# 48 of 128 U tiles of a layer split into halves earlier, kept in DRAM, and loaded as halves

### What is the reference?

```python
q = (x @ w_pq).reshape(bsz, seq, PEER_HEADS, 2, PEER_KEY_DIM)
scores = jnp.einsum('bshcd,hcnd->bshcn', q, sub_keys)
top_v, top_i = lax.top_k(scores, PEER_TOPK)
...
best_v, best_pos = lax.top_k(cand, PEER_TOPK)
idx = jnp.take_along_axis(cand_idx, best_pos, axis=-1)
gate = jax.nn.softmax(best_v, axis=-1)
...
h = jax.nn.gelu(jnp.einsum('ted,td->te', expert_u[it], xt))
return jnp.einsum('te,ted->td', gt * h, expert_v[it])
```

### What was edited?

In the front of each layer 48 U tiles, those of groups 7 to 10, 16 to 19 and 25 to 28 of the 32 groups of four, are loaded into free parts of the work space, split by ScalarE and VectorE, and stored as f16 halves in DRAM. Eight stand beside the input projections, 8 beside the output projection of the mixer, 6 beside the memory's keys and values, 16 beside the memory's queries, 10 beside its output projection. In the U stage these tiles are loaded as halves, of the same 512 KB, straight into the buffers that TensorE reads; ScalarE and VectorE don't touch them. The two halves now stand in one buffer, `w16`. Semaphores are merged to find room for the new ones, and the first four gathers of V rows wait for the last sums over U rows.

```diff
+E_IN, E_OUT, E_KV, E_MQ, E_MO = 8, 8, 6, 16, 10
+E_SLOTS = 4
+def early_in(m, sp, a, layer, e):
+    if early_previous(e) is not None:
+        sp.wait_ge(m.early_low, early_previous(e) + 1)
+    sp.dma_start(early_buffers(m, e)[0], a.experts[layer, EARLY[e]]).then_inc(m.early_loaded[early_slot(e)], 16)
+def early_out(m, sp, e):
+    sp.wait_ge(m.early_low, e + 1)
+    sp.dma_start(m.halves[e].rearrange("p (z c) -> p z c", z=2), early_buffers(m, e)[1])\
+        .then_inc(m.early_stored[early_slot(e)], 16)
+def early_turn(m, sp, a, layer, e):
+    early_out(m, sp, e)
+    if e + E_SLOTS < N_EARLY:
+        early_in(m, sp, a, layer, e + E_SLOTS)
+def early_high(m, act, e):
+    whole, halves = early_buffers(m, e)
+    act.wait_ge(m.early_loaded[early_slot(e)], early_before(e) * 16 + 16)
+    if early_before(e):
+        act.wait_ge(m.early_stored[early_slot(e)], early_before(e) * 16)
+    m.nc.scalar.activation(halves[:, 0, :], whole, ACT.Copy, scale=WS).then_inc(m.early_high, 1)
+def early_low(m, dve, e):
+    whole, halves = early_buffers(m, e)
+    dve.wait_ge(m.early_high, e + 1)
+    m.nc.vector.scalar_tensor_tensor(halves[:, 1, :], whole, WS, halves[:, 0, :], ALU.mult, ALU.subtract)\
+        .then_inc(m.early_low, 1)
...
 # memory attention, ScalarE, beside the query projection
             split_high(m, act, (n + RING) // RING, n % RING)
+            for z in range(2):
+                early_high(m, act, E_FIRST_MQ + 2 * f + z)
...
 # memory attention, VectorE, in the residual of the output projection
             ln_dve_total(m, dve, m.ln_mem, step, f)
+            for e in (E_FIRST_MO + f,) if f < RING else range(E_FIRST_MO + 2 * f - RING, E_FIRST_MO + 2 * f - RING + 2):
+                if e < N_EARLY:
+                    early_low(m, dve, e)
...
+N_Q = 4
+EARLY_GROUPS = [R_PICK + tt * R_TOK + R_SEL + 1 + q for tt in range(ST_N) for q in range(N_Q)]
+EARLY = [g * RING + k for g in EARLY_GROUPS for k in range(RING)]
...
 # U stage, SyncE
-            load_tile(m, sp, a.experts[layer, j], R_0 + R_PQ + j // RING, j % RING)
+            p = j - (RING - 1)
+            if p in EARLY:
+                sp.wait_ge(m.tile_used, (R_0 + R_PQ) * RING + p + 1)
+                sp.dma_start(m.w16[:, p % RING, :, :], m.halves[EARLY.index(p)].rearrange("p (z c) -> p z c", z=2))\
+                    .then_inc(m.block_in[p % RING], 16)
+            if j not in EARLY:
+                load_tile(m, sp, a.experts[layer, j], ring_turn(j // RING), j % RING)
...
 # U stage, VectorE (ScalarE likewise)
         def slot(j):
-            split_low(m, dve, R_0 + R_PQ + 1 + j // RING, j % RING)
+            if j // RING + 1 not in EARLY_GROUPS:
+                split_low(m, dve, ring_turn(j // RING + 1), j % RING)
```

More of the change, by code:

```diff
@@ L82, in load_tile, with split_high @@
     sp.dma_start(m.wf[:, k, :], src).then_inc(m.loaded[k], 16)
-def split_high(m, act, r, k, slot=None):
+def split_high(m, act, r, k, slot=None, used=None):
     slot = k if slot is None else slot
     act.wait_ge(m.loaded[k], r * 16 + 16)
-    act.wait_ge(m.tile_used, r * RING + k + 1)
+    act.wait_ge(m.tile_used, (r if used is None else used) * RING + k + 1)
     m.nc.scalar.activation(m.wh[:, slot, :], m.wf[:, k, :], ACT.Copy, scale=WS).then_inc(m.high_done, 1)
@@ L104, in prefetched_sp, with early_slot, early_before, early_previous @@
         sp.sem_inc(m.loaded[k], 16)
+E_IN, E_OUT, E_KV, E_MQ, E_MO = 8, 8, 6, 16, 10
+E_FIRST_KV = E_IN + E_OUT
+E_FIRST_MQ = E_FIRST_KV + E_KV
+E_FIRST_MO = E_FIRST_MQ + E_MQ
+N_EARLY = E_FIRST_MO + E_MO
+E_SLOTS = 4
+def early_slot(e):
+    return e % 2 if e < E_IN else (e - E_IN) % E_SLOTS
+def early_before(e):
+    return sum(early_slot(i) == early_slot(e) for i in range(e))
+def early_previous(e):
+    return max((i for i in range(e) if early_slot(i) == early_slot(e)), default=None)
+def early_buffers(m, e):
+    s = early_slot(e)
+    whole = (7168, 8192)[s] if e < E_IN else 12288 + s * D
+    halves = (9216, 13312)[s] if e < E_IN else (16384, 17408, 18432, 21760)[s]
+    return (m.work[:, whole:whole + D],
+            m.work[:, halves:halves + D].bitcast(F16).rearrange("p (z c) -> p z c", z=2))
+def early_in(m, sp, a, layer, e):
[21 more added lines that the diff above has]
+        .then_inc(m.early_low, 1)
 def wait_tile(m, pe, r, k):
@@ L549, in sync @@
         for n in range(RING, T_MQ):
+            if E_IN + 2 > n - RING >= 2:
+                early_out(m, sp, n - RING - 2)
+            if n - RING < E_IN:
+                early_in(m, sp, a, layer, n - RING)
             load_tile(m, sp, a.proj[layer, n], n // RING, n % RING)
+            if n == RING + E_IN + 3:
+                for k in range(2):
+                    sp.wait_ge(m.early_stored[k], 16 * E_IN // 2)
+                sp.dma_start(qh[96:P, :, :], a.mask[:, 0:1, :].to_broadcast([32, MH, SEQ])).then_inc(m.weights, 16)
+            if n == N_IN + N_OUT - 1:
+                sp.wait_ge(m.ssm_y, 3)
+                sp.wait_ge(m.mla_y, 3)
+                for e in range(E_IN, E_IN + E_SLOTS):
+                    early_in(m, sp, a, layer, e)
+            if E_OUT >= n - (N_IN + N_OUT) >= 1:
+                early_turn(m, sp, a, layer, E_IN + n - (N_IN + N_OUT) - 1)
             if n == RING + 1:
@@ L556, in sync @@
                     sp.dma_start(flat, src[layer]).then_inc(m.weights, 16)
-                for z, dst in enumerate((qh, kh)):
-                    sp.dma_start(dst[96:P, :, :], a.mask[:, z:z + 1, :].to_broadcast([32, MH, SEQ]))\
-                        .then_inc(m.weights, 16)
+                sp.dma_start(kh[96:P, :, :], a.mask[:, 1:2, :].to_broadcast([32, MH, SEQ])).then_inc(m.weights, 16)
                 sp.dma_start(memf, a.mem.rearrange("(k p) t -> p k t", p=P)).then_inc(m.mem_in, 16)
@@ L830, in scalar @@
                 split_high(m, act, (n + RING) // RING, n % RING)
+            if n < E_IN:
+                early_high(m, act, n)
             if n <= 2:
@@ L943, in scalar @@
             split_high(m, act, n // RING, n % RING)
+            early_high(m, act, E_IN + f)
         def memory_tile(t):
@@ L971, in scalar @@
             memory_tile(t)
+            if t >= N_MK + N_MV - E_KV:
+                early_high(m, act, E_FIRST_KV + t - (N_MK + N_MV - E_KV))
     def gpsimd(pool):
@@ L1033, in vector @@
             split_low(m, dve, (n + RING) // RING, n % RING)
+            if n < E_IN:
+                early_low(m, dve, n)
             if n == T_KRS + 3:
@@ L1209, in vector @@
             low_tile(N_IN + RING + f)
+            early_low(m, dve, E_IN + f)
         ln_params(m, dve, m.ln_mix, par)
@@ L1230, in vector @@
             low_tile(n)
+            early_low(m, dve, E_FIRST_KV + n - (T_KV + 10 + KT // 2))
     return sync, tensor, scalar, gpsimd, vector
@@ L1269, in sync @@
             load_tile(m, sp, a.proj[layer, n], n // RING, n % RING)
+            if T_MO > n >= T_MO - E_KV:
+                early_turn(m, sp, a, layer, E_FIRST_KV + n - (T_MO - E_KV))
+            if n >= T_MO:
+                for z in range(2):
+                    early_turn(m, sp, a, layer, E_FIRST_MQ + 2 * (n - T_MO) + z)
         for n in range(T_PQ, T_PQ + SKIPPED):
@@ L1272, in sync @@
             sp.sem_inc(m.loaded[n % RING], 16)
+        for e in range(E_FIRST_MO, N_EARLY):
+            early_turn(m, sp, a, layer, e)
     def tensor(pe):
@@ L1376, in scalar @@
             split_high(m, act, n // RING, n % RING)
+            early_high(m, act, E_FIRST_MO + n - (T_MO + RING))
+        for e in range(E_FIRST_MO + RING, N_EARLY):
+            early_high(m, act, e)
         act.wait_ge(m.high_done, T_PQ)
@@ L1396, in vector @@
             split_low(m, dve, n // RING, n % RING)
+            for z in range(2):
+                early_low(m, dve, E_FIRST_MQ + 2 * (n - T_MQ - RING) + z)
         def low(h):
@@ L1470, with ring_turn @@
 CPH = CPT // (R_CHUNK * RING)
+SELECT_US = 2.3
+N_Q = 4
+EARLY_GROUPS = [R_PICK + tt * R_TOK + R_SEL + 1 + q for tt in range(ST_N) for q in range(N_Q)]
+EARLY = [g * RING + k for g in EARLY_GROUPS for k in range(RING)]
+assert len(EARLY) == N_EARLY
+R_V = R_0 + R_PQ + R_U - len(EARLY_GROUPS)
+def ring_turn(g):
+    return R_0 + R_PQ + g - sum(x < g for x in EARLY_GROUPS)
 def share(j):
@@ L1481, in other_work @@
         return 9.0
+    split = 0.0 if j // RING + 1 in EARLY_GROUPS else 1.3
     if j >= EB - R_LAST * RING:
-        return 1.3
+        return split
     at = (j - R_PICK * RING) % (R_TOK * RING)
     if at < R_SEL * RING:
-        return 1.3 + (len(share(at)) * 2.3 if j >= (R_PICK + R_TOK) * RING else 0.0)
+        return split + (len(share(at)) * SELECT_US if j >= (R_PICK + R_TOK) * RING else 0.0)
     if at < (R_SEL + 1) * RING:
-        return 3.4
+        return split + 2.1
     if at < (R_SEL + 2) * RING:
-        return 1.4
-    return 1.3 + CPH * 2.8
+        return split + 0.1
+    return split + CPH * 2.8
 def storing(j):
@@ L1590, in keep @@
                         .then_inc(done, 16)
```

(99 more changed lines are left out.)

10 lines of the change are left out of this document (5 added, 5 removed).

### Where does the old version spend its time?

How to read it: one execution, slowest core, us unless ns; L and a number is a source line. 1 busy time by engine, 2 the same in 40 slices (tenths; PEclk the granted TensorE clock), 3 DMA queues, 4 the chain that set the end, 5 groups by cost and what they waited for, 6 DMA issues and landing times. The chain is left out here.

```text
span 3742.9 us, 58433 instructions
## 1 busy us (share of the span) xinstructions
PE 3377.1 (90%) x20022; PEld 1965.5 (53%) x20022; DVE 2881.4 (77%) x5252; ACT 1497.4 (40%) x2010; POOL 1005.7 (27%) x742
## 2 busy tenths in 40 slices
PE   7899988989888899999888989889797979999996
PEld 3444644556454556666444446345464646566663
DVE  5766537888989768888847665488889897788887
ACT  4324423335353533333343244233353535333333
POOL 0510100151414124444324101002413141244443
PEclk9989998999999999999998999999999999999998
DMA  5001412496969699999640013126878696999995
GB/s 176 30 1 34 134 36 101 168 360 213 338 224 338 207 393 381 375 386 370 240 147 12 1 52 129 51 88 229 322 249 318 234 334 221 390 376 382 382 367 197
DMA packets 386932, 840.93 MB, mean 225 GB/s; under 512 B 33376, under 2 KB 232032, under 8 KB 386016
## 3 DMA queue, kind: packets, MB, share of 16 engines
q1 hardware_dynamic: 312480, 565.39, 42.7%
q0 software_dynamic: 73728, 268.47, 19.1%
q10 hardware_dynamic: 576, 5.37, 0.4%
HBM read 732.14 MB, written 106.95 MB: 224 GB/s over the span
## 5 line engine op out<-in xcount | busy, mean ns | idle before, releaser
L118 PE MATMUL ps<-xh,wh 128*128 128x384 f16 (+1 forms) x2880 | 994.8, 345 | 145.0 <-DVE wl L95 67.8
L95 DVE SCALAR_TENSOR_TENSOR wl<-wf,wh 128x1024 f16<-128x1024 f32 x656 | 803.2, 1226 | 360.0 <-ACT wh L89 346.2
L89 ACT ACTIVATE wh<-wf 128x1024 f16<-128x1024 f32 x656 | 690.6, 1053 | 897.9 <-PE ps L1709 538.8
L119 PE MATMUL ps<-xl,wh 128*128 128x384 f16 (+1 forms) x2880 | 993.3, 345 | 0.0
L120 PE MATMUL ps<-xh,wl 128*128 128x384 f16 (+1 forms) x2880 | 992.5, 345 | 0.0
L1707 PE MATMUL ps<-work,wh 128*128 128x384 f16 x2048 | 667.8, 326 | 6.0 <-DVE work L2013 3.8
L1709 PE MATMUL ps<-work,wl 128*128 128x384 f16 x2048 | 667.7, 326 | 0.0
L1708 PE MATMUL ps<-work,wh 128*128 128x384 f16 x2048 | 667.7, 326 | 0.0
L1823 POOL DMA_INDIRECT xT<-urows,small x256 | 360.6, 1409 | 1086.8 <-DVE xT L1885 808.6
L1831 POOL DMA_INDIRECT work<-experts,small x256 | 441.4, 1724 | 600.4 <-DVE work L2022 590.9
L118 PEld LDWEIGHTS ps<-xh,wh 128*128 128x128 f16 x2880 | 284.6, 99 | 390.5 <-issue 64.4
(11 more groups left out here) (372 smaller groups left out, 4118.9 us busy)
## 6 DMA issues: line engine op xcount, KB each, us to landing
wf<-experts SPq DMA_DIRECT2D x512, 512.0 KB, 5.9
wf<-proj SPq DMA_DIRECT2D x144, 512.0 KB, 3.4
gates<-work SPq DMA_DIRECT2D x96, 512.0 KB, 8.5
work<-hid SPq DMA_DIRECT2D x256, 192.0 KB, 4.5
work<-gates SPq DMA_DIRECT2D x256, 192.0 KB, 5.3
hid<-work SPq DMA_DIRECT2D x192, 192.0 KB, 6.4
hid<-small SPq DMA_DIRECT2D x64, 192.0 KB, 6.3
xsave<-xT ACTq DMA_DIRECT2D x2, 2048.0 KB, 6.5
```

Of the source, the lines that this page charges most:

```text
L89: m.nc.scalar.activation(m.wh[:, slot, :], m.wf[:, k, :], ACT.Copy, scale=WS).then_inc(m.high_done, 1)
L95: m.nc.vector.scalar_tensor_tensor(m.wl[:, slot, :], m.wf[:, k, :], WS, m.wh[:, slot, :], ALU.mult, ALU.subtract).then_inc(m.split_done, 1)
L118: m.nc.tensor.matmul(out, wh[:, k, :], xh[:, k, 0:n], start=(k == order[0]), stop=False)
L119: m.nc.tensor.matmul(out, wh[:, k, :], xl[:, k, 0:n], start=False, stop=False)
```

### How fast was the old version?

| | |
|---|---|
| time, median of 3 runs | 3741.63 us (3736.41 to 3749.1) |
| profiled execution: its own time, as its span | 3742.9 us |
| TensorE busy | 3377.1 us, 90% |
| VectorE busy | 2881.4 us, 77% |
| ScalarE busy | 1497.4 us, 40% |
| GpSimd busy | 1005.7 us, 27% |
| all transfers | 840.93 MB, mean 225 GB/s |

### What was predicted before the run?

The prediction took VectorE to bound the U stage's pick and chunk groups. From 3742 us it took off 90 for the stage and added 24 for the front: 3676 us, range 3632 to 3725.

### Did it help?

Change in run time: +0.43%.

The changed kernel took 3762.64 us (median of 5 runs, 3751.51 to 3767.99) beside 3742.81 us before (5 runs): a ratio of 1.0043, interval 1.0027 to 1.0059. It is slower by 20 us, where 66 us faster was predicted. Its profiled execution took 3762.67 us, with a span of 3760.9 us.

What follows compares the result with a forecast made beforehand.

Steps and rivals of the forecast that it cites:

- What bounds the U stage: First layer's U stage, pick and chunk groups: VectorE bounds them; TensorE's large waits, of 82 us in all, end on it.
- The gain in the stage: U stage: 59 us of VectorE work leaves, not all comes back; 45 us a layer, 90 us for two.
- The cost in the front: Front of each layer: 12 us a layer, 24 us for two, an estimate of a fifth of the moved 59 us.
- a conversion waiting for its transfer: Front, most around the memory attention's query and output projections, 26 tiles: it holds back evacuations and residual additions on in-order engines.
- a window at a transfer share of 0.31: Front, 450 to 480 us: VectorE has room, busy 8.62 us of 30, with TensorE at 27.63.
- The opposite case: Front as a chain: 60% of 96 conversions of 2.28 us on its path, 131 us paid against 90, near 3783 us; slower 0.08.

### Why was the prediction wrong?

**What came out.** The kernel took 3762.6 us where the kernel before took 3742.8. It is slower because the work moved into the front costs 62 us there (3762.6 us with it, 3700.2 with that work left out), while the U stage that it left gives back only 39. The prediction added up 90 us of gain and 24 of cost. Both terms were mis-sized, the gain by 51 us, the cost by 38. With either of them right the kernel would have been faster: 90 gained against 62 paid leave 28, 39 against 24 leave 15.

**What bounds the U stage: right in part, and it didn't carry as far as was counted.** The prediction said that VectorE holds TensorE in the pick and chunk groups of the U stage, and taking work from VectorE there does shorten the stage: with 48 tiles loaded as halves and nothing added elsewhere the kernel took 3700.2 us, 39 less than the 3738.9 beside it.

**The gain in the stage: 45 us a layer predicted, 20 measured (24 in the U stages of the trace).** This is the larger miss. The term took 59 us of VectorE work, saw 82 us of waits of TensorE on VectorE, and took off a quarter by judgement. But a wait that ends on VectorE can be one that VectorE itself spent waiting. VectorE's busy time in the first layer's U stage fell by 53 us, from 554.5 to 501.6; its stage by 23. The rest became VectorE's own waiting:

```profile
DVE w L95 <- ACT w L89: 51.5, 18, 7.4
DVE xT L2028 <- DMA xT<-urows,small: 43.5, 35, 4.0
DVE work L2118 <- PE ps L1826: 23.8, 18, 3.1
```

These are VectorE's waits in the changed kernel's U stage (total, times, longest). For gathered rows of U it waits 43.5 us where it was 32.5; for TensorE to take up the chunks' factors 23.8 where that did not occur; for high halves 51.5, not 56.6. With these 29.7 us and the 23 of the stage the 53 are found again. With only the 24 tiles split ahead of the chunks loaded as halves, the wait for rows rose to 48.7 us; with only the 24 split between the chunks, TensorE became the one waited for, 23.7 us. Each half was worth the same (3718.1 and 3721.7 us, both 0.994 of the kernel before), so no half of the moved work was more on the path than the other.

Ahead of the chunks it can be seen tile by tile. From the last step of a block's selection to the first factor VectorE has eight sums over gathered rows to do and, in the kernel before, four low halves; here in the second block, before and in the changed kernel:

```profile
1019.27 0.42 DVE L1960 TENSOR_TENSOR rs<-sq 128x256 f32<-128x256 f16 x1
...
1036.48 0.68 DVE L1975 TENSOR_TENSOR work<-iota_rep,rs 128x1024 f16<-128x1024 f16 x1
```

```profile
1033.12 0.42 DVE L2103 TENSOR_TENSOR rs<-sq 128x256 f32<-128x256 f16 x1
...
1050.43 0.69 DVE L2118 TENSOR_TENSOR work<-iota_rep,rs 128x1024 f16<-128x1024 f16 x1
```

Four conversions, 4.9 us, are gone, and the stretch takes 17.3 us where it took 17.2: the sums stand in VectorE's queue ahead of the factors, and the waits for their rows grew from 2.7 to 6.9 us. In the four such stretches of the two layers' second and third blocks the mean went from 18.6 to 18.0 us. Among the chunks, from the first factor to the last, six blocks took 47.1 to 48.5 us before and 43.9 to 44.9 after, with seven conversions, 8.6 us, fewer: there VectorE now waits for TensorE, which ran without a gap from 1064 to 1094 us. In the second block the U tiles gain 4.4 us before this stretch and 2.8 in the chunks, and lose 1.2 in between.

**The cost in the front: 12 us a layer predicted, 31 measured. This is what made the kernel slower than before.** The prediction saw that VectorE has room in the front (8.6 of 30 us busy) and charged a fifth of the moved work. With the front's work alone, and the U stage as before, the kernel took 3803.7 us, 65 more than before; taking the front's work out of the changed kernel gives 62.

**Where: named rightly.** The prediction said that a conversion waiting for its transfer would hold back what stands behind it, most of all around the projections of the memory attention. With the 26 early tiles there left out the kernel took 3708.7 us: 54 of the 62 us were theirs, and the 22 beside the mixer and the keys and values cost 8.

**Why it costs: transfers first, order second.** With all conversions at their places but no transfers in the front, the kernel took 3719.4 us. So of 62 us 43 go with the transfers and 19 with the order. In the traces 23 of the 43 lie between the memory's queries and the U stage (281.9 and 277.2 us with transfers, 268.3 and 268.2 without), and the cause is shown for these; most of the others lie in the mixer, where it is open (see below). The transfers could have been priced from the trace of before: a query tile took 5.18 us, and beside it 16 early tiles in 8 slots want two loads and two stores of 512 KB more than the one ring tile, 2.62 MB or 506 GB/s, where the fullest window shown of before had 393. The changed kernel moved 420 GB/s there and took 6.24 us a tile, and the attention's softmax on ScalarE began behind the last of them. Without transfers the tiles were back at 5.18 us. The prediction judged the front by its engines and by a window at a transfer share of 0.31, before anything was added to it.

**The order: the prediction's in-order engines, and a queue it didn't name.** SyncE's queue is in order as well. The last stores of halves stood ahead of the loads of the PEER query tiles, and wait for VectorE's low halves. The first such load went out at 539.4 us before, 50 us ahead of use, and at 582.4 us after, 33 us ahead; VectorE then stood 6.6 us between residual and layer norm, and 4.7 us even without any transfers in the front. The other half of the order's 10 us a layer, 5.5 us, lies ahead of the memory's output projection, where the last conversions stand between the last query and the softmax; how it divides further was not tried.

**The opposite case** that the prediction priced, the front as a chain (131 us of 219), gave the direction but not the size: the whole front was 62 to 65 us, and mostly transfers, not conversions in a row.

**Left open.** From the memory's queries to the U stage the changed kernel loses 24 and 19 us in the two layers against 258.0 us with nothing in the front: 43 of the 62, by place. Most of the rest lies in the mixer, whose length in 16 passes of eight traces varies from 240.6 to 258.1 us. The three longest (256 to 258 us) had a mean granted clock of 0.86 to 0.87 of 2.4 GHz, the four of 242 us or less 0.93 to 0.94. The six passes of kernels that keep transfers in the front take 252.6 us in the mean, the ten others 244.0, but the six also have passes of 244 and 248 us. Whether the early tiles bring the lower clock wasn't tried. It is the same in the memory attention: between its last query tile and its output projection the granted clock was 0.82 and 0.89 in the changed kernel, 0.88 in both layers without the transfers and 0.97 with nothing in the front, and how much of the loss there is the clock's wasn't separated.

### What carries over to other kernels?

Work moved into a stage with idle engines has to be priced in bytes per step of that stage too: add what is loaded and stored to what is loaded already, divide by the step, and compare with the highest rate that the trace shows. Look in every in-order queue, that of the issuing engine as well, for what comes to stand behind the added waits. Before work is taken from an engine that others wait for, look at what that engine will wait for itself once the work is gone; here, in the two places that were tried, a conversion of 1.23 us taken away gave about half a microsecond.

### What did the runs show of the hardware?

Loads from DRAM and stores to it, 512 KB each, by SyncE's queue, held 413 to 425 GB/s together for some 25 us, over the 393 to 399 of the fullest windows before; a transfer's median time from issue to landing was then 8.9 to 9.8 us, where the page of before has 3.4 us for the same projection tiles. The Trainium skill, in "DMA: Bandwidth & Descriptors", section "Specifications", gives 435 GB/s as the ceiling of the SBUF side. The trace agrees: its fullest slice, 425 GB/s, stays 2% under that.
